# A mixer and mixture-of-experts layer on one core: expert 0's inputs ahead of the routing work, and the down biases in a later put-back

## The edit

Expert 0's gathered rows are copied, turned and scaled right after the gather. The turning of slots and gates moves between expert 0's gate and up products, VectorE's ranking behind the scaling of the rows, the products that find the order behind the up products, and the taking of the order behind expert 0's hidden values. The choice of slots for expert 1 reads the unsorted table. Two idle products ahead of the turning go. The down biases get buffers of their own (bd, Pb) and are added in the put-back inside expert 6's products, as a second product into the same bank; the put-back in expert 0 goes, so all counts of acc_done and sc_done are lower by 4.

```diff
+        bd = view(acts, 8192, 256)
+        Pb = view(acts, 8448, TN)
-        sorted_ps = ps[:, 3, 0:6 * NE]
+        sorted_ps = ps[:, 7, 0:6 * NE]
@@ loads
-            sp.wait_ge(ev["wo_used"], 1)
             for q in range(4):
-                sp.dma_start(ys[QUAR * q:QUAR * q + NE, 0:256], I["b_down"][:, 256 * q:256 * (q + 1)]
+                sp.dma_start(bd[QUAR * q:QUAR * q + NE, :], I["b_down"][:, 256 * q:256 * (q + 1)]
                              ).then_inc(ev["y_back"], 16)
@@ VectorE
-            STT(krow, cntf, 32.0, iota_f[:, 0:NE], ALU.mult, ALU.subtract)
...
-            V.memset(zero32, 0.0).then_inc(ev["rank_ready"], 1)
...
-            v.wait_ge(ev["sg_tr"], 1)
-            V.tensor_copy(SG[0:64, :], ps[0:64, 6, 0:TN]).then_inc(ev["sg_ready"], 1)
-            V.tensor_copy(Pm[:, 0, :], ps[:, 7, 0:TN]).then_inc(ev["p_ready"], 1)
             take_inputs(0)
+
+            STT(krow, cntf, 32.0, iota_f[:, 0:NE], ALU.mult, ALU.subtract)
...
+            V.memset(zero32, 0.0).then_inc(ev["rank_ready"], 1)
+
+            def take_gates():
+                v.wait_ge(ev["sg_tr"], 1)
+                V.tensor_copy(SG[0:64, :], ps[0:64, 6, 0:TN]).then_inc(ev["sg_ready"], 1)
+                V.tensor_copy(Pb, ps[:, 7, 0:TN]).then_inc(ev["p_ready"], 1)
@@
             def next_slots(i, small_next):
                 v.wait_ge(ev["xg_done"], i * 2 + 2)
-                choose_slots(slotp_s, i + 2, QUAR if small_next else CAP).then_inc(ev["s_ready"], 1)
+                source = slotp if isinstance(i, int) and i == 0 else slotp_s
+                choose_slots(source, i + 2, QUAR if small_next else CAP).then_inc(ev["s_ready"], 1)
@@
             def big_expert(i, k, small_next):
-                add_back(i * 4)
-                if isinstance(i, int) and i == 0:
-                    take_order()
+                start = isinstance(i, int) and i == 0
+                if not start:
+                    add_back(i * 4 - 4)
                 gate_in(i)
+                if start:
+                    take_gates()
                 next_slots(i, small_next)
                 hidden(i, k, i * 2)
+                if start:
+                    take_order()
@@ TensorE
-            def scatter_s(m, n4):
+            def scatter_s(m, n4, with_bias):
                 if m > 1:
                     pe.wait_ge(ev["acc_done"], n4 + m - 1)
                 for h_ in range(2):
...
+                    h = MM(dst, ys[rows, cols], Pm[rows, 0, :], start=True, stop=not with_bias)
+                    if with_bias:
+                        h = MM(dst, bd[rows, cols], Pb[rows, :], start=False, stop=True)
@@
-            pe.wait_ge(ev["gates_ready"], 1)
-            for j, (c, r) in enumerate(tok):
-                TR(ps[0:NE, 6, c:c + r], slotp[0:r, j, 1:NE + 1])
...
-            h.then_inc(ev["sg_tr"], 1)
@@
-                keep_busy(2, 1)
@@
+            def turn_gates():
+                pe.wait_ge(ev["gates_ready"], 1)
+                for j, (c, r) in enumerate(tok):
+                    TR(ps[0:NE, 6, c:c + r], slotp[0:r, j, 1:NE + 1])
+                    MM(ps[32:32 + NE, 6, c:c + r], gates[0:r, j, 1:NE + 1], ident[0:r, 0:r], start=True, stop=True)
+                    for q in range(4):
+                        h = MM(ps[QUAR * q:QUAR * q + NE, 7, c:c + r], gates[0:r, j, 1:NE + 1], ident[0:r, 0:r], start=True, stop=True)
+                h.then_inc(ev["sg_tr"], 1)
@@
             def find_order():
                 by_place = pick[0:NE, 1:NE + 1]
                 pe.wait_ge(ev["rank_ready"], 1)
+                pe.wait_ge(ev["p_ready"], 1)
@@
             def small_back(i):
                 former_ready(i)
                 for m in range(4):
-                    scatter_s(m, i * 4)
+                    scatter_s(m, i * 4 - 4, i == 6)
@@
                 def gate_up(n):
                     gate_of(n, w, back)
-                    if first_up:
-                        pe.wait_ge(ev["order_ready"], 1)
+                    if i == 0:
+                        turn_gates()
                     bias(2, 96)
                     up_of(n, w)
 
                 by_width(count, gate_up)
+                if i == 0:
+                    find_order()
+                    pe.wait_ge(ev["xg_out"], 2)
                 pe.wait_ge(ev["s_ready"], i + 2)
...
                 by_width(count, lambda n: turn_hidden(n, i * 2))
-                pe.wait_ge(ev["acc_done"], i * 4 + 4)
+                if i == 0:
+                    pe.wait_ge(ev["order_ready"], 1)
+                else:
+                    pe.wait_ge(ev["acc_done"], i * 4)
                 pick_slots()
@@
-            def first_back():
-                small_back(0)
-                find_order()
-
-            big_expert(0, weights_of(0, 0, 16), first, first_back, second, True)
+            big_expert(0, weights_of(0, 0, 16), first, lambda: None, second)
```

More of the change, by code:

```diff
@@ L717, in finish @@
                 for m in range(4):
-                    a.wait_ge(ev["acc_done"], n_extra * 4 + NE * 4 + m + 1)
+                    a.wait_ge(ev["acc_done"], n_extra * 4 + NE * 4 - 4 + m + 1)
                     final_squares(m)
@@ L1157, in hidden @@
                        ).then_inc(ev["hdn_ready"], 1)
-            v.wait_ge(ev["sg_tr"], 1)
-            V.tensor_copy(SG[0:64, :], ps[0:64, 6, 0:TN]).then_inc(ev["sg_ready"], 1)
-            V.tensor_copy(Pm[:, 0, :], ps[:, 7, 0:TN]).then_inc(ev["p_ready"], 1)
             take_inputs(0)
+            STT(krow, cntf, 32.0, iota_f[:, 0:NE], ALU.mult, ALU.subtract)
+            TT(ktmp, cntf, eye4, ALU.mult)
+            v.drain()
+            V.memset(krow[:, 0:1], 1.0e6)
+            V.memset(krow[:, 1:2], 5.0e5)
+            V.tensor_reduce(cntcol, ktmp, AX, ALU.add)
+            v.drain()
+            TT(krow2, krow, eye4, ALU.mult)
+            v.drain()
+            V.tensor_reduce(kcol, krow2, AX, ALU.add)
+            v.drain()
+            TS(ktmp, krow, kcol, None, ALU.is_gt)
+            v.drain()
+            V.tensor_reduce(rank, ktmp, AX, ALU.add)
+            v.drain()
+            TS(wrap_a, rank, 5.5, -28.0, ALU.is_gt, ALU.mult)
+            TS(wrap_b, rank, 9.5, -28.0, ALU.is_gt, ALU.mult)
+            TS(wrap_c, rank, 14.5, -28.0, ALU.is_gt, ALU.mult)
+            TS(is_small, rank, NE - NSMALL - 0.5, None, ALU.is_gt)
+            TS(fix1, rank, 1.0, -5.0, ALU.is_equal, ALU.mult)
+            TS(fix16, rank, 16.0, None, ALU.is_equal)
+            TS(place, rank, -4.0, 53.0, ALU.mult, ALU.add)
+            v.drain()
+            STT(wrap_a, rank, 6.0, wrap_a, ALU.mult, ALU.add)
+            TT(wrap_b, wrap_b, wrap_c, ALU.add)
+            TT(place, place, is_small, ALU.mult)
+            TT(fix16, fix16, fix1, ALU.add)
+            TS(krow2, eye4, is_small, None, ALU.mult)
+            v.drain()
+            TT(wrap_a, wrap_a, wrap_b, ALU.add)
+            TT(place, place, fix16, ALU.add)
+            v.drain()
+            TT(place, wrap_a, place, ALU.add)
+            v.drain()
+            TS(pick[:, 2:NE + 1], iota_f[:, 1:NE], place, None, ALU.is_equal)
+            V.memset(slotp_s, -FAR)
+            V.memset(cnts[0:1, :], 0)
+            v.drain()
+            V.memset(zero32, 0.0).then_inc(ev["rank_ready"], 1)
[3 more added lines that the diff above has]
+                V.tensor_copy(Pb, ps[:, 7, 0:TN]).then_inc(ev["p_ready"], 1)
             def take_order():
@@ L1225, in _ @@
             for m in range(4):
-                v.wait_ge(ev["sc_done"], NE * 4 + m + 1)
+                v.wait_ge(ev["sc_done"], NE * 4 - 4 + m + 1)
                 both = accT.rearrange("p (h m) t -> p m h t", h=2)[:, m]
@@ L1273, in _ @@
                         h.then_inc(ev["p_ready"], 1)
-                        add_back(j * 4 + 4 * (NE + 1))
+                        add_back(j * 4 + 4 * NE)
             v.drain()
@@ L1606, in scatter_s @@
                 for h_ in range(2):
-                    q = m // 2 + 2 * h_
-                    h = MM(ps[:, BACK_BANK[m] + h_, 0:TN], ys[QUAR * q:QUAR * (q + 1), P * (m % 2):P * (m % 2 + 1)],
-                           Pm[QUAR * q:QUAR * (q + 1), 0, :], start=True, stop=True)
+                    rows, cols = slice(QUAR * (m // 2 + 2 * h_), QUAR * (m // 2 + 2 * h_ + 1)), slice(P * (m % 2), P * (m % 2 + 1))
+                    dst = ps[:, BACK_BANK[m] + h_, 0:TN]
+                    h = MM(dst, ys[rows, cols], Pm[rows, 0, :], start=True, stop=not with_bias)
+                    if with_bias:
+                        h = MM(dst, bd[rows, cols], Pb[rows, :], start=False, stop=True)
                 h.then_inc(ev["sc_done"], 1)
@@ L1636, in _ @@
             pe.wait_ge(ev["cnt_ready"], 1)
-            pe.wait_ge(ev["gates_ready"], 1)
-            for j, (c, r) in enumerate(tok):
-                TR(ps[0:NE, 6, c:c + r], slotp[0:r, j, 1:NE + 1])
-                MM(ps[32:32 + NE, 6, c:c + r], gates[0:r, j, 1:NE + 1], ident[0:r, 0:r], start=True, stop=True)
-                for q in range(4):
```

(12 more changed lines are left out.)

## The computation

```python
def moe_ffn(u, w_router, b_router, w_gate, b_gate, w_up, b_up, w_down, b_down):
    logits = (xf @ w_router + b_router).astype(F32)
    top_val, top_idx = lax.top_k(logits, TOP_K)
    gates = jax.nn.softmax(top_val, axis=-1).astype(u.dtype)
    ...
    def expert_rows(args):
        xblk, e = args
        gt = jnp.minimum(xblk @ w_gate[e] + b_gate[e], SWIGLU_LIMIT)
        up = jnp.clip(xblk @ w_up[e] + b_up[e], -SWIGLU_LIMIT, SWIGLU_LIMIT)
        hdn = (up + 1.0) * gt * jax.nn.sigmoid(gt * SWIGLU_ALPHA)
        return hdn @ w_down[e] + b_down[e]

    yb = lax.map(expert_rows, (xb, block_expert)).reshape(rows, D_MODEL)
    out = jnp.zeros((t + 1, D_MODEL), u.dtype).at[buf_tok].add(yb * buf_gate[:, None])[:t]
```

## The kernel as it stood

| | |
|---|---|
| median of 3 runs | 1259.48 us (1254.93 to 1263.06) |
| the profiled execution: its time, its span | 1256.86 us, 1255.0 us |
| TensorE matmul busy | 1169.7 us, 93% of the span |
| VectorE, ScalarE busy | 487.4 us, 197.0 us |
| granted TensorE clock, mean | 0.971 |
| moved by DMA | 452.62 MB, 361 GB/s over the span |
| the chain that ended last | PE 63%, DMA 21%, DVE 13% |

### One profiled run, no edit

One profiled execution on the slowest core, in us unless ns is written; L12 is line 12 of the kernel. 1 busy time (PEld: TensorE's weight loads), 2 busy tenths in 40 slices (PEclk: granted clock), 3 DMA queues, 4 the chain that ended last, 5 costly groups with the idle time before them and its releaser, 6 DMA issues.

```text
span 1255.0 us, 20776 instructions
## 1 busy us (share of the span) xinstructions
PE 1169.7 (93%) x8462; PEld 568.1 (45%) x8462; DVE 487.4 (39%) x1090; ACT 197.0 (16%) x432; POOL 5.4 (0%) x33
## 2 busy tenths in 40 slices
PE   8999988999999989888899999999999899999896
PEld 6888767875334333333333433333433334343333
DVE  2999997105332322232222332221333222233233
ACT  2144513012111101011100111100111100111012
POOL 0000000000000000000000000000000000000000
PEclk9999998999999988998999999899999999999989
DMA  9542338924999999999999999999999999999994
GB/s 393 233 171 78 132 130 295 357 109 155 392 403 426 426 426 427 427 426 427 426 427 427 399 428 426 426 426 410 414 426 426 425 428 371 423 426 428 425 427 182
DMA packets 37074, 452.62 MB, mean 361 GB/s; under 512 B 5112, under 2 KB 5656, under 8 KB 10080
## 3 DMA queue, kind: packets, MB, share of 16 engines
q1 hardware_dynamic: 35344, 449.02, 86.0%
q10 hardware_dynamic: 1616, 1.82, 0.4%
HBM read 443.57 MB, written 7.25 MB: 359 GB/s over the span
## 4 chain that ended last, share of the span: by engine, by line
PE 63%; DMA 21%; DVE 13%; issue 2%; DVEq 1%; ACT 0%; POOL 0%; SPq 0%; POOLq 0%; ACTq 0%
PE ps L1556 26%; DMA ring<-in_w_experts 20%; PE ps L1599 9%; DVE acts L777 5%; PE ps L1523 3%; PE ps L1318 3%; PE ps L1425 3%; PE ps L1292 2%; PE ps L1482 2%; PE ps L1608 2%; PE ps L1538 2%; PE ps L1566 2%; PE ps L1416 1%; DVE acts L1137 1%; DVE acts L872 1%
## 5 line engine op out<-in xcount | busy, mean ns | idle before, releaser
L1556 PE MATMUL ps<-ring,extra 128*64 128x512 f32 x1824 | 415.6, 607 | 10.3 <-DMA ring<-in_w_experts 8.0
L1556 PEld LDWEIGHTS ps<-ring,extra 128*64 128x64 f32 x1824 | 127.0, 139 | 276.6 <-issue 260.8
L1599 PE MATMUL ps<-ring,extra 128*32 128x256 f32 x3072 | 191.9, 397 | 21.5 <-DMA ring<-in_w_experts 21.4
L1137 DVE TENSOR_TENSOR acts<-ps,acts 128x528 f32<-128x528 f32 x128 | 85.2, 704 | 261.3 <-PE ps L1566 157.6
L1599 PEld LDWEIGHTS ps<-ring,extra 128*32 128x32 f32 x3072 | 94.3, 113 | 114.8 <-issue 36.0
L777 DVE SCALAR_TENSOR_TENSOR acts<-ring,small,acts 128x256 f32<-128x256 f32 x224 | 91.2, 474 | 1.1 <-ACT acts L489 1.1
L1318 PE MATMUL ps<-acts,ring 128*128 128x280 f32 (+1 forms) x320 | 75.3, 394 | 0.3 <-ACT ring L562 0.3
L1318 PEld LDWEIGHTS ps<-acts,ring 128*128 128x128 f32 x320 | 60.5, 190 | 14.2 <-issue 1.0
L1142 DVE TENSOR_SCALAR extra<-ps 128x512 f32<-128x512 f32 x32 | 22.1, 692 | 114.9 <-PE ps L1556 114.9
L1318 PE MATMUL ps<-acts,extra 128*128 128x280 f32 x256 | 61.3, 400 | 1.9 <-DVE acts L759 1.9
L1151 DVE TENSOR_SCALAR extra<-ps 128x512 f32<-128x512 f32 x32 | 22.1, 689 | 95.5 <-PE ps L1556 78.9
(11 more groups left out here) (307 smaller groups left out, 892.0 us busy)
## 6 DMA issues: line engine op xcount, KB each, us to landing
ring<-in_w_experts SPq DMA_DIRECT2D x192, 2048.0 KB, 28.1
ring<-in_w_in_t SPq DMA_DIRECT2D x5, 2048.0 KB, 21.0
extra<-in_w_in_t SPq DMA_DIRECT2D x4, 2048.0 KB, 11.1
extra<-in_w_out_t SPq DMA_DIRECT2D x4, 1024.0 KB, 5.9
ring<-in_w_out_t SPq DMA_DIRECT2D x4, 1024.0 KB, 6.4
ring<-in_state_t SPq DMA_DIRECT2D x8, 512.0 KB, 7.7
ring<-dtx_rows SPq DMA_DIRECT2D x8, 512.0 KB, 6.4
out_ssm_s_t<-ring SPq DMA_DIRECT2D x8, 512.0 KB, 7.0
```

Of the source, the lines that this page charges most:

```text
L1137: TT(both, ps[:, BACK_BANK[m]:BACK_BANK[m] + 2, 0:TN], both, ALU.add).then_inc(ev["acc_done"], 1)
L1556: hs.append(MM(dst, src[:, o:o + HALF], weight(w, p, k, 512 * h_, 512), start=(fresh and kk == 0), stop=(kk == KT - 1), skip_group_check=T ...
L1599: hs.append(MM(dst, src[:, o:o + QUAR], weight(w, p, k, 256 * q, 256), start=(fresh and kk == 0), stop=(kk == KT - 1), skip_group_check=True))
```

## Forecast, written ahead of the run

TensorE's order was to bound the kernel around expert 0, transfers behind it. Gains of 2.9 and 2.8 us less 1.9 and 0.8 given back leave 3.0: 1259.5 to 1256.5 us, within 1250 to 1263.

## Measured

New time over old: 0.9951, so close to no change.

The changed kernel takes 1249.84 us in the median of 20 runs (1247.01 to 1255.97); the kernel before, 1256.78 us (20 runs, 1251.78 to 1263.06). The ratio is 0.9951 with a 95% interval of 0.9937 to 0.9966, so 6.2 us are gained, between 4.3 and 7.9. The forecast was 3.0 us and 1256.5 us, from a start of 1259.48. The gain is twice the forecast, and within 1% as forecast.

The account below looks back on a forecast made before the run.

Parts of the forecast that it names:

- Expert 0's gate: With the rows first, the start of expert 0's gate was expected at about 301.0 for 303.89, 2.9 us gained.
- The put-back and the order finding between the gate products: 3.9 us between expert 0's first eight gate products and the other 24; 2.8 go, as order finding only moves.
- the turning of slots and gates: About 1.9 us ahead of expert 0's gate, given back between its gate and up products.
- The order finding: About 1.1 us between expert 0's gate products, expected only to move behind its up products.
- The wait for the order: TensorE's new wait on VectorE's taking of the order, behind all of the hidden work: about 0.8 us given back.
- The first released load: Expected at 304.8 for 311.65, 6.9 us earlier; its followers wait for products, so the stream runs dry in between.
- TensorE's lead: Expert 0's down products start at 326.4 for 329.39, 3.0 us earlier, and that is what stays.
- Eight more products in the sixth expert: In the sixth expert's put-back, about a microsecond of TensorE under a stream that is full.
- The way to the other side: Order comes late behind hidden work; TensorE and first ordered load stand several microseconds, ending at 1263 us; no separate chance given.

## Review

### Why the prediction was right in kind and half the size

The main cause: TensorE's work in expert 0 became shorter, and the end keeps that. From the start of expert 0's gather to its down products it took 34.13 us at full clock before the change and 30.1 after (31.59 less 1.47 lost at the lower clock), 4.0 us less. Every weight load from expert 2 on waits for products behind that point (the first went out 4.0 us behind the start of the down products in both kernels, at 330.14 for 333.41), and soon after it the transfers are full (a DMA share of 0.98 from 340 to 360 us, then 1.00 to 1.01 up to 1220). By 400 us they were 3.8 us ahead of those of the kernel before (368 GB/s for 352 over 100 us, 1.6 MB at 426 GB/s), with the down products starting 3.26 us earlier in the same two executions: 0.72 of that was there at the gather, and 1.47 had gone to the clock. The kernel ends 6.2 us earlier (4.3 to 7.9). With 6.05 us of products whose result nobody reads put ahead of expert 0's down, everything else as changed, it took 1258.57 us, a ratio of 0.9997 to the kernel before: the gain was gone.

Most of it comes from one part of the change. With the down biases moved out of expert 0 and nothing else, the kernel took 1250.1 us, a ratio of 0.9945 (0.9921 to 0.9970), no less gain than the whole; with 2.94 us of such idle products at the place that their put-back had had, it took 1257.2 us, 0.9998. In the traces the biases alone give 2.9 us (22.59 for 25.50 from expert 0's gate to its down products) and the whole change 4.0, so moving the turning, the ranking and the order finding behind expert 0's inputs adds 1.1, which the times can't resolve.

Point by point:

- Expert 0's gate was to start 2.9 us earlier, counted from the gather: it was 5.78 us behind it for 8.63, 2.85. Right.
- The put-back and the order finding between the gate products were to free 3.9 us and the turning of slots and gates to give 1.9 back. From the start of gate to the start of up it was 11.37 us for 12.09, and 9.90 with the 1.47 lost at the lower clock taken off: 2.2 for the forecast 2.0. Right in size; that the clock would fall there was not foreseen.
- The order finding was to add 1.1 us behind the up products. From the start of up to the gather of expert 1 it was 9.15 us for 8.77, only 0.4, since the idle 1.68 us ahead of that gather did not come again; 0.82 us of idle inside the order finding did. This is one mis-sized term.
- The wait for the order was put at 0.8 us. It was 0.57, and the stretch from gather to down 0.65 longer. Right.
- The first released load was to come 6.9 us earlier and to be worth nothing beyond TensorE's lead. It came 6.16 earlier. With that load at 303.95, 7.7 us ahead of the kernel before, and TensorE held back, nothing was gained, so the early load alone is worth nothing. But that it adds nothing to TensorE's lead goes too far: with the load held to 313.87 and TensorE's work as changed the transfers were 2.1 us further back by 400 us than in the changed kernel (359 GB/s for 368), 0.9 of it because the stage ahead of expert 0 ended later in that execution, so the early load was worth about 1.2 us there. That kernel took 1254.28 us, a ratio of 0.9975 (0.9951 to 0.9999) for 0.9951; the 3.0 us between them are too uncertain to size it.
- Eight more products in the sixth expert were to cost a microsecond that nobody sees. They cost 1.7, right behind a wait of 2 us for weights. Right.
- The step that failed is the size: 3.0 us of lead, carried one for one, for a measured 6.2. One microsecond is the mis-sized sum above (4.0 at full clock): 0.7 of it the order finding, 0.2 the stretch from gate to up, the rest the wait for the order. What is left, 2.2 us by the middle of the interval and 0.3 by its edge, the profiles of this stage don't account for. A second profile of the unchanged kernel had 37.20 us between gather and down for 34.13, with two falls of the clock (3.1 us), so one profile before and one after can't show such a remainder: the falls come at other places in each execution. The mean of two profiles before is 35.7 us, of three with the whole change 31.7, which again is 4.0. The kernel with the biases moved alone has such a remainder too (6.9 us measured, 3.8 to 9.9, for 2.9 in the trace), and it went with the rest when the time was put back, so it is no separate cause that pays over 3 us. The transfers show one place where it can come from. From 400 to 1000 us the kernels before and after move nearly the same (426 GB/s each up to 600, then 421 for 422), but from 1000 to 1200 us the changed one moved 422 GB/s for 417, another 2.3 us. That stretch does not follow the time of the kernel: the unchanged kernel's second profile has 419, the held load 415, and the kernel with the biases moved and the time put back has 424 and is as slow as before. So whether the rest is the change or the spread of the runs stays open.
- The way to the other side was an order that comes late and holds up TensorE and the first ordered load. The order did come late for the queue, which stood 2.6 us for it, up to 324.9; before the change it didn't wait for it. It cost nothing, as that load hung on a down product until 330.14 anyway, and TensorE waited 0.57 us.

### What to carry to other kernels

Where a stream of transfers is full to the end, look at the last piece of compute that it hangs on before it fills: a microsecond taken from there stays in the lead of the whole stream (here 4.0 us at full clock in compute, 3.8 in the transfers by 400 us, 4.3 to 7.9 at the end), and work that need not stand there (here the biases' put-back) is best moved under a later wait for data. Starting the stream's first transfer earlier is no substitute, as it then runs dry at the next release; beside the shorter compute it was worth about 1.2 us in one trace. And a gain of half a per cent is not to be read from one profile on each side: the length of the same stage in two profiles of the same kernel differed by 3 us.

### What the runs showed of the hardware

TensorE's clock fell to its lower level for a few microseconds between 293 and 333 us in seven of eight profiles, a fall costing 1.2 to 1.7 us as a rule, behind idle times of 0.70 us (the changed kernel) or 1.59 (with its idle products back); but the first profile of before had idle times of 0.73 and 1.68 us there and no fall. With one gap filled by idle products the next 32 products ran at full clock (7.09 us for 8.56, 8.71 and 8.78 in three profiles without them), but a fall came some 20 us later, at the gather; this is one profile. The Trainium skill, page "TensorE: Matmul & The Clock Gate", section "What's actually happening", has the gate at half or full rate, 1.2 or 2.4 GHz, and says that its observation runs freely and isn't started by the kernel, so that the same program may change level at another place. These traces agree with that: the unchanged kernel had no fall between 293 and 333 us in one profile and two in the other.

The stage ahead varies too: expert 0's gather started between 291.65 and 295.52 us in the eight profiles, though no kernel differs from another before it in what TensorE computes.
